# Second layer's attention projections: separate norm chains for query and key/value rows, and the query up-projection taken one weight unit at a time

## The diff under test

- The mean square, root and scaling of the query rows (two token blocks) and of the key/value rows (four) become two chains, each with a root of its own. The six transposes of the normalised query rows stand on TensorE between the two units of the key/value down-projection, the eight of the key/value rows after the second unit of the query up-projection.
- The query up-projection goes unit by unit: for each of the three units, all products with that slice of rows are made, into eight half banks for the plain parts and two banks for the rotated ones, and the unit is given back at once. New `added_product` adds to what the bank has. Two heads share a bank and are copied out in one instruction.
- The high and low parts of the key/value up-projection's two units are made among this work, not after it.
- The transposes of the rotated keys stand after product group 5 of the key/value up-projection's 16, those of the rotated queries after groups 9 and 11; its groups go round the banks in another order (`KV_BANK`).

The diff:

```diff
--- before.py
+++ after.py
@@ -346,7 +346,7 @@
         ckvn = work[:, 768:1792].rearrange("p (b n) -> p b n", b=NB)
         kr2 = work[:, 1792:2304].rearrange("p (b n) -> p b n", b=NB)
         qrt = work[:, 2304:3328].rearrange("p (b n) -> p b n", b=2)
-        rot = work[:, 4096:5120]
+        rot = [work[:, 3328:3840], work[:, 10752:11264]]
         GG = work[:, 4096:6144].rearrange("p (a n) -> p a n", a=2)
         ACC = work[:, 2048:4096].rearrange("p (b n) -> p b n", b=2)
         GGm = work[:, 4096:5120]
@@ -396,7 +396,7 @@
                 gelu_made q_copied kv_copied gn_ms gn_root vn_ready mix_done gated cat_turned
                 cat_high cat_low qk_turned qk_ready qn_ready kn_ready
                 g_done u_done silu_made hid_made fd_high fd_ready
-                c_copied c_turned c_scaled c_high c_ready kr_ready kr_turned kr_copied
+                c_copied cq_normed ckv_normed c_turned c_scaled c_high c_ready kr_ready kr_turned kr_copied
                 qr_done qr_copied qr_ready qr_turned qr_moved qn_done qn_moved kv_done kv_moved
                 logits_done route1 route_exp mask_made pos_done route_ready
                 sel_made gathered selt_done xg_scaled xg_high xg_ready selt_copied
@@ -766,6 +766,7 @@
         fin, fout = rows_of(ffn_w_in[0]), rows_of(ffn_w_out[0])
         wdq, wdkv, wuq, wukv, wo = (rows_of(w[0]) for w in (mla_w_dq, mla_w_dkv, mla_w_uq, mla_w_ukv, mla_w_o))
 
+        KV_BANK = [6, 7, 0, 1, 2, 3] * 2 + [6, 7, 2, 3]
         MLA_W = [4 * CQ] * 2 + [4 * (CKV + CROPE)] * 2 + [1536] * 3 + [2048] * 2 + [2048] * 4
 
         def mla_src(j):
@@ -1087,36 +1088,50 @@
             act.wait_ge(unit_used, N_MLA + 2)
             for b in range(2):
                 act.activation(cqn[:, b, :], PS[:, b, 0:CQ], ACT.Copy).then_inc(s["c_copied"], 1)
-            for j in (4, 5):
-                split_high(act, N_MLA + j, 0, MLA_W[j])
+            split_high(act, N_MLA + 4, 0, MLA_W[4])
+            act.wait_ge(s["gn_ms"], 4)
+            act.activation(sc[:, 96:98], sc[:, 96:98], ACT.Sqrt).then_inc(s["gn_root"], 1)
+
+            def c_upper(k):
+                act.wait_ge(s["c_scaled"], k + 1)
+                dst = cqh[:, k, :] if k < 3 else ckh[:, k - 3, :]
+                act.activation(dst, tmp[:, (k % 2) * 512:(k % 2) * 512 + (256 if k < 3 else 512)], ACT.Copy).then_inc(s["c_high"], 1)
+
+            for k in range(3):
+                c_upper(k)
+            split_high(act, N_MLA + 5, 0, MLA_W[5])
             act.wait_ge(unit_used, N_MLA + 4)
             for b in range(NB):
                 act.activation(ckvn[:, b, :], PS[:, 2 + b, 0:CKV], ACT.Copy).then_inc(s["c_copied"], 1)
                 act.activation(kr2[:, b, 0:CROPE], PS[:, 2 + b, CKV:CKV + CROPE], ACT.Copy).then_inc(s["c_copied"], 1)
-            act.wait_ge(s["gn_ms"], 4)
-            act.activation(sc[:, 96:102], sc[:, 96:102], ACT.Sqrt).then_inc(s["gn_root"], 1)
             split_high(act, N_MLA + 6, 0, MLA_W[6])
-            for k in range(5):
-                act.wait_ge(s["c_scaled"], k + 1)
-                dst = cqh[:, k, :] if k < 3 else ckh[:, k - 3, :]
-                act.activation(dst, tmp[:, (k % 2) * 512:(k % 2) * 512 + (256 if k < 3 else 512)], ACT.Copy).then_inc(s["c_high"], 1)
+            act.wait_ge(s["gn_ms"], 5)
+            act.activation(sc[:, 98:102], sc[:, 98:102], ACT.Sqrt).then_inc(s["gn_root"], 1)
+            for n in range(N_MLA + 7, N_MLA + 9):
+                split_high(act, n, 0, MLA_W[n - N_MLA])
+            for k in range(3, 5):
+                c_upper(k)
             for b in range(2):
                 act.wait_ge(s["qr_done"], b + 1)
                 act.activation(qrt[:, b, :], PS[:, b, :], ACT.Copy).then_inc(s["qr_copied"], 1)
-            for h in range(8):
-                act.wait_ge(*((s["qn_done"], h + 1) if h < 7 else (unit_used, N_MLA + 7)))
-                act.activation(qnT[:, h, :], PS[:, 2 + h % 4, 0:256], ACT.Copy).then_inc(s["qn_moved"], 1)
-            act.wait_ge(s["kr_turned"], 1)
-            act.activation(krT, PS[:, 7, :], ACT.Copy).then_inc(s["kr_copied"], 1)
-            for n in range(N_MLA + 7, N_MLA + 9):
-                split_high(act, n, 0, MLA_W[n - N_MLA])
-            for p in range(4):
-                act.wait_ge(s["qr_turned"], p + 1)
-                act.activation(qrT[:, p, :], PS[:, 6 + p % 2, 0:256], ACT.Copy).then_inc(s["qr_moved"], 1)
+            for i in range(4):
+                act.wait_ge(*((s["qn_done"], i + 1) if i < 3 else (unit_used, N_MLA + 7)))
+                act.activation(qnT[:, 2 * i:2 * i + 2, :].rearrange("p h t -> p (h t)"), PS[:, 2 + i, :], ACT.Copy).then_inc(s["qn_moved"], 1)
+
+            def qr_move(p):
+                act.wait_ge(s["qr_turned"], p // 2 * 2 + 2)
+                act.activation(qrT[:, p, :], PS[:, 5 - p // 2, (p % 2) * 256:(p % 2 + 1) * 256], ACT.Copy).then_inc(s["qr_moved"], 1)
+
             for j in range(16):
                 act.wait_ge(*((s["kv_done"], j + 1) if j < 15 else (unit_used, N_MLA + 9)))
                 dst = knT[:, j, :] if j < 8 else V1[:, (j - 8) // 2, ((j - 8) % 2) * 512:((j - 8) % 2 + 1) * 512]
-                act.activation(dst, PS[:, j % 6, :], ACT.Copy).then_inc(s["kv_moved"], 1)
+                act.activation(dst, PS[:, KV_BANK[j], :], ACT.Copy).then_inc(s["kv_moved"], 1)
+                if j == 5:
+                    act.wait_ge(s["kr_turned"], 1)
+                    act.activation(krT, PS[:, 4, :], ACT.Copy).then_inc(s["kr_copied"], 1)
+                if j in (9, 11):
+                    for p in (j - 9, j - 8):
+                        qr_move(p)
             att_act(act, 1, lambda j: split_high(act, N_MLA + 9 + j))
             act.wait_ge(att[1]["o"], 8)
             act.wait_ge(s["gg_stored"], 32)
@@ -1466,21 +1481,13 @@
             dve.wait_ge(s["c_copied"], 2)
             link(dve.tensor_tensor(tmp[:, 0:768].rearrange("p (b n) -> p b n", b=2), cqn, cqn, ALU.mult))
             link(dve.tensor_reduce(sc[:, 96:98], tmp[:, 0:768].rearrange("p (b n) -> p b n", b=2), AXX, ALU.add))
-            link(dve.tensor_scalar(sc[:, 96:98], sc[:, 96:98], 1.0 / CQ, EPS, ALU.mult, ALU.add))
-            for j in (4, 5):
-                vector_low(dve, N_MLA + j, 0, MLA_W[j])
-            dve.wait_ge(s["c_copied"], 10)
-            link(dve.tensor_tensor(tmp[:, :].rearrange("p (b n) -> p b n", b=NB), ckvn, ckvn, ALU.mult))
-            link(dve.tensor_reduce(sc[:, 98:102], tmp[:, :].rearrange("p (b n) -> p b n", b=NB), AXX, ALU.add))
-            dve.tensor_scalar(sc[:, 98:102], sc[:, 98:102], 1.0 / CKV, EPS, ALU.mult, ALU.add).then_inc(s["gn_ms"], 1)
+            dve.tensor_scalar(sc[:, 96:98], sc[:, 96:98], 1.0 / CQ, EPS, ALU.mult, ALU.add).then_inc(s["gn_ms"], 1)
+            vector_low(dve, N_MLA + 4, 0, MLA_W[4])
             dve.wait_ge(s["gn_root"], 4)
-            link(dve.reciprocal(sc[:, 112:118], sc[:, 96:102]))
+            link(dve.reciprocal(sc[:, 112:114], sc[:, 96:98]))
             for b in range(2):
-                dve.tensor_scalar(cqn[:, b, :], cqn[:, b, :], sc[:, 112 + b:113 + b], None, ALU.mult)
-            for b in range(NB):
-                last = dve.tensor_scalar(ckvn[:, b, :], ckvn[:, b, :], sc[:, 114 + b:115 + b], None, ALU.mult)
-            last.then_inc(s["c_copied"], 1)
-            vector_low(dve, N_MLA + 6, 0, MLA_W[6])
+                last = dve.tensor_scalar(cqn[:, b, :], cqn[:, b, :], sc[:, 112 + b:113 + b], None, ALU.mult)
+            last.then_inc(s["cq_normed"], 1)
 
             def c_lower(k):
                 w = 256 if k < 3 else 512
@@ -1488,28 +1495,48 @@
                 dve.wait_ge(s["c_high"], k + 1)
                 dve.tensor_tensor(d, tmp[:, (k % 2) * 512:(k % 2) * 512 + w], u.bitcast(F32), ALU.subtract).then_inc(s["c_ready"], 1)
 
-            for k in range(5):
+            def c_scale(k):
                 w = 256 if k < 3 else 512
-                dve.wait_ge(s["c_turned"], k + 1)
-                if k >= 2:
-                    dve.wait_ge(s["c_ready"], k - 1)
-                dve.tensor_scalar(tmp[:, (k % 2) * 512:(k % 2) * 512 + w], PS[:, 6 + k % 2, 0:w], vec[:, 48 + k:49 + k], None,
+                src = PS[:, 6 + k // 2, (k % 2) * 256:(k % 2 + 1) * 256] if k < 3 else PS[:, 3 + k, :]
+                dve.wait_ge(s["c_turned"], max(k + 1, 2))
+                dve.tensor_scalar(tmp[:, (k % 2) * 512:(k % 2) * 512 + w], src, vec[:, 48 + k:49 + k], None,
                                   ALU.mult).then_inc(s["c_scaled"], 1)
-                if k:
-                    c_lower(k - 1)
+
+            c_scale(0)
+            c_scale(1)
+            c_lower(0)
+            dve.wait_ge(s["c_ready"], 1)
+            c_scale(2)
+            c_lower(1)
+            c_lower(2)
+            vector_low(dve, N_MLA + 5, 0, MLA_W[5])
+            dve.wait_ge(s["c_copied"], 10)
+            dve.wait_ge(s["c_ready"], 3)
+            link(dve.tensor_tensor(tmp[:, :].rearrange("p (b n) -> p b n", b=NB), ckvn, ckvn, ALU.mult))
```

(126 more changed lines are left out.)

## What the kernel has to compute

```python
def mla_keys_values(h, w_dkv, kv_norm_g, w_ukv, cos, sin):      # h: latent or context rows
    kv_in = h @ w_dkv                                           # 1024 -> 256 + 64
    c_kv = rms_norm(kv_in[..., :C_KV_RANK], kv_norm_g)          # C_KV_RANK = 256
    k_rope = kv_in[..., C_KV_RANK:][:, :, None, :]
    if cos is not None:
        k_rope = apply_rope(k_rope, cos, sin)
    kv = (c_kv @ w_ukv).reshape(bsz, n, C_HEADS, C_NOPE + C_V)  # 256 -> 8 x (128 + 128)
    k_nope, v = kv[..., :C_NOPE], kv[..., C_NOPE:]
    ...

def mla_queries(h, w_dq, q_norm_g, w_uq, cos, sin):             # latent rows only in this layer
    c_q = rms_norm(h @ w_dq, q_norm_g)                          # 1024 -> 384
    q = (c_q @ w_uq).reshape(bsz, n, C_HEADS, C_NOPE + C_ROPE)  # 384 -> 8 x (128 + 64)
    q_nope, q_rope = q[..., :C_NOPE], q[..., C_NOPE:]
    if cos is not None:
        q_rope = apply_rope(q_rope, cos, sin)
    ...

def mixer_mla(...):
    ... o_l = block_attention(q_l, keys, values, scale)
    y_l = o_l.reshape(bsz, n, C_HEADS * C_V) @ w_o
```

## Baseline

| | |
|---|---|
| time, median of 3 runs | 1827.49 us (1827.34 to 1832.23) |
| span of the profiled execution | 1829.6 us |
| TensorE matmul (PE) busy | 1694.4 us, 93% of the span |
| TensorE weight load (PEld) busy | 1169.2 us, 64% |
| VectorE (DVE) busy | 783.2 us, 43% |
| ScalarE (ACT) busy | 662.9 us, 36% |
| GpSimd (POOL) busy | 283.2 us, 15% |
| read from HBM | 468.13 MB, mean 257 GB/s of DMA |
| chain that ended last | PE 73%, DMA 9%, DVE 6%, ACT 5%, POOL 4%, issue 2% |

### Its profile

How to read it: one execution, slowest core, us unless ns; L and a number is a source line. 1 busy time by engine, 2 the same in 40 slices (tenths; PEclk the granted TensorE clock), 3 DMA queues, 4 the chain that set the end, 5 groups by cost and what they waited for, 6 DMA issues and landing times.

```text
span 1829.6 us, 21720 instructions
## 1 busy us (share of the span) xinstructions
PE 1694.4 (93%) x8938; PEld 1169.2 (64%) x8939; DVE 783.2 (43%) x942; ACT 662.9 (36%) x719; POOL 283.2 (15%) x104
## 2 busy tenths in 40 slices
PE   4999798999999988897999999999999999999995
PEld 2676486778878877556665565665755646666662
DVE  2247524222223255255564355553655545444332
ACT  3222424122222253444354343453434433333430
POOL 0100012011010121001221222221212311112110
PEclk8999899999999998998999999999999999999997
DMA  9773721453322223112799999999999999899980
GB/s 382 277 293 143 275 89 52 179 184 96 111 93 86 66 79 115 46 61 101 261 411 409 408 400 371 409 409 404 403 370 409 409 400 384 307 356 356 356 305 24
DMA packets 157910, 470.64 MB, mean 257 GB/s; under 512 B 8457, under 2 KB 34034, under 8 KB 151154
## 3 DMA queue, kind: packets, MB, share of 16 engines
q1 hardware_dynamic: 154610, 463.28, 67.0%
q10 hardware_dynamic: 3200, 5.96, 0.9%
HBM read 468.13 MB, written 1.07 MB: 256 GB/s over the span
## 4 chain that ended last, share of the span: by engine, by line
PE 73%; DMA 9%; DVE 6%; ACT 5%; POOL 4%; issue 2%; SPq 1%; DVEq 0%; ACTq 0%
PE PS L322 15%; PE PS L324 14%; PE PS L323 14%; PE PS L2248 7%; DMA raw<-in_moe_w_in_dram 4%; POOL low L303 4%; ACT high L294 3%; PE PS L2422 3%; PE PS L2263 3%; DVE low L303 2%; DMA ah_behind<-in_moe_w_in_dram 2%; DMA raw<-in_ada_w_dram 2%; PE PS L1842 2%; PE PS L2183 2%; PE PS L2184 2%
## 5 line engine op out<-in xcount | busy, mean ns | idle before, releaser
L303 DVE TENSOR_TENSOR low<-raw,high 128x2048 fp32r<-128x2048 f32 (+3 forms) x171 | 354.8, 2082 | 346.3 <-ACT high L294 346.3
L294 ACT ACTIVATE high<-raw 128x2048 fp32r<-128x2048 f32 (+2 forms) x171 | 322.9, 1892 | 384.7 <-PE PS L324 240.8
L322 PE MATMUL PS<-high,ah 128*128 128x512 f32 (+2 forms) x918 | 368.7, 402 | 28.8 <-DVE low L303 11.9
L323 PE MATMUL PS<-low,ah 128*128 128x512 f32 (+2 forms) x918 | 358.2, 390 | 0.0
L324 PE MATMUL PS<-high,al 128*128 128x512 f32 (+2 forms) x918 | 357.8, 390 | 0.0
L303 POOL TENSOR_TENSOR low<-raw,high 128x1024 fp32r<-128x1024 f32 (+2 forms) x56 | 184.5, 3295 | 1100.6 <-ACT high L294 1086.5
L322 PEld LDWEIGHTS PS<-high,ah 128*128 128x128 f32 x918 | 174.4, 190 | 108.2 <-issue 34.0
L324 PEld LDWEIGHTS PS<-high,al 128*128 128x128 f32 x918 | 174.5, 190 | 36.0
L323 PEld LDWEIGHTS PS<-low,ah 128*128 128x128 f32 x918 | 174.8, 190 | 31.7
L322 PE MATMUL PS<-ah,high 128*128 128x512 f32 (+1 forms) x392 | 152.1, 388 | 2.9 <-issue 2.9
L324 PE MATMUL PS<-ah,low 128*128 128x512 f32 (+1 forms) x392 | 150.8, 385 | 0.0
(11 more groups left out here) (360 smaller groups left out, 1773.2 us busy)
## 6 DMA issues: line engine op xcount, KB each, us to landing
raw<-in_moe_w_in_dram SPq DMA_DIRECT2D x150, 1024.0 KB, 13.7
raw<-in_moe_w_out_dram SPq DMA_DIRECT2D x75, 1024.0 KB, 10.8
raw<-in_ada_w_dram SPq DMA_DIRECT2D x48, 1024.0 KB, 9.0
X<-in_moe_w_in_dram SPq DMA_DIRECT2D x28, 1024.0 KB, 13.8
ah_behind<-in_moe_w_in_dram SPq DMA_DIRECT2D x25, 1024.0 KB, 13.1
raw<-in_ffn_w_in_dram SPq DMA_DIRECT2D x22, 1024.0 KB, 5.1
al_behind<-in_moe_w_in_dram SPq DMA_DIRECT2D x21, 1024.0 KB, 14.0
al_behind<-in_moe_w_out_dram SPq DMA_DIRECT2D x16, 1024.0 KB, 11.2
```

Of the source, the lines that this page charges most:

```text
L294: act.activation(high[n % SPL][:, 0:width], buf[:, 0:width], ACT.Copy).then_inc(high_made, 1)
L303: eng.tensor_tensor(low[n % SPL][:, c0:c1], buf[:, c0:c1], high[n % SPL][:, c0:c1].bitcast(F32), ALU.subtract).then_inc(low_made[n % SPL], 1)
L322: pe.matmul(o, sh, mh, start=start, stop=False)
L323: pe.matmul(o, sh, ml, start=False, stop=False)
```

## On the chip

The kernel now needs 1.1% less time.

The changed kernel takes 1809.14 us (median; 1804.77 to 1810.65) where the kernel before takes 1827.61 us beside it: a ratio of 0.9892, 95% interval 0.9869 to 0.9916. It is faster by about 18.5 us.

The account below looks back on a forecast made before the run. TensorE was taken as bound by a serial chain on other engines. Removing 12.0 + 8.75 + 3.6 = 24.3 us, less 3.9 for transposes and 1.5 of waiting, nets 18.9 us: 1808.6 us, range 1803 to 1815.

Parts of the forecast that it names:

- The two holes: TensorE's stretches ahead of the query and the key/value up-projection products, 12.0 and 8.75 us, both claimed to be removed.
- The slow matmuls behind each hole: After each hole about nine 512-column matmuls lose 0.2 us each: 1.8 us a hole, 3.6 us claimed removed.
- The transposes given back: 26 transposes on TensorE now stand between products and cost 0.15 us each, 3.9 us given back.
- The remaining wait: Ahead of the key/value products TensorE still waits for the low part of unit 8, estimated at 1.5 us.
- The sum: Over the second layer's projections, 24.3 us removed less the 3.9 and 1.5 us given back: net 18.9 us.
- The rest of the program: After the stage, the experts' weight stream starts with TensorE's progress and moves with it, so the 18.9 us is kept.
- the strongest way to no gain: The experts' weight stream sets the end, time returns as waiting for weights, about 1827 us stays; same had chance 0.05.

## Looking back

### Why the prediction was right

The prediction was 1808.6 us, from the kernel before at 1827.5 us; the changed kernel took 1809.1 us. That the two lie 0.5 us apart is closer than the runs (1804.8 to 1810.7 us) can tell; what counts is that its steps hold.

The main cause is that TensorE no longer stands idle between the second layer's projections: two stretches of 20.7 us in all, in which it did 26 transposes and otherwise waited for VectorE and ScalarE, became one wait of 1.75 us. The stage that the change touches, from TensorE's transposition of the gate columns just ahead of the down-projections to the first score product of the attention, went from 82.6 to 62.9 us in the two profiles. The steps of the prediction, one by one:

- **The two holes.** It said that TensorE lost 12.0 us between the down-projections and the first query product, and 8.75 us ahead of the key/value products, and that the change closes both. In the traces these stretches are 11.96 and 8.75 us before, and 0 and 1.75 us after. The 26 transposes now stand among products.
- **The slow matmuls behind each hole.** It put 1.8 us on each, 3.6 in all. The query products took 14.54 us before and 12.78 after (13.66 less 0.88 for eight transposes among them), the key/value products 24.69 before and 22.82 after (24.14 less 1.32 for twelve): 1.76 and 1.87 us. Filling the waits of the kernel before with matmuls whose results nobody reads took 1.9 us from the stage, all of it behind the second hole; for the first the size rests on the steps of the products, since the fill did not keep the clock up there.
- **The transposes given back.** It took 0.15 us each from four that had taken 0.60, 3.9 us in all. Counted by how much later the products behind them step on, they took 0.11 us each (0.66 for six, 0.88 for eight, three times 0.44 for twelve), 2.9 us. This is the one term that was clearly mis-sized, by 1.0 us: the price was read from the length of a row of four transposes, whose end includes the tail of the last one. The changed kernel shows the same 0.60 for four, though the next product starts 0.35 us behind their start (and then steps by 0.32 instead of 0.23):

```profile
725.11 0.60 PE L2144 MATMUL PS<-K,work 128*128 128x128 f32 x4
725.46 0.48 PE L322 MATMUL PS<-ah,high 128*128 128x512 f32 x1
```

- **The remaining wait.** An estimate of 1.5 us for the low part of the second key/value unit; it measured 1.75.
- **The sum.** 20.71 + 3.63 - 2.86 - 1.75 = 19.7 us, against 18.9 forecast; the stage became 19.8 us shorter. The slow matmuls are sized here as differences of the same stretches, so that this sum closes is bookkeeping and no test of its own.
- **The rest of the program.** It said that the experts' weight stream starts with TensorE's progress and moves with it; the strongest way to no gain was that the stream's end stays where it was. From the first score product to the end the eight profiled kernels took 1061.4 to 1065.9 us, while their stages went from 62.9 to 83.2 us. What the stage gains arrives at the end, and nothing is handed back.

What the prediction did not say, and the runs showed: the three parts of the change (two norm chains for one; the query units used and given back one by one, with the key/value units' parts made under them; the transposes of the rotated parts among later products) are not three independent gains. With the norms put back into one chain the stage was 10.9 us longer than after the change; with the rotated parts put back ahead of the key/value products, 7.4 us; with the three query units used together, 17.1 us (in the better of two orders of VectorE's work). These add up to 35.4 us where the whole change brought 19.8. The same runs, read from the kernel before, with the sum of TensorE's waits in the stage (without 0.7 us ahead of the attention, which all have):

| parts of the change in the kernel | stage | shorter than before | TensorE's waits | ratio of the times |
|---|---|---|---|---|
| none | 82.6 us | | 15.0 us | |
| units one by one | 83.2 us | -0.6 us | 15.6 us | 1.0004 (0.9990 to 1.0019) |
| separate chains, later rotated parts (better of the two orders) | 80.0 us | 2.6 us | 14.4 us | 0.9992 (0.9979 to 1.0005) |
| units one by one, later rotated parts | 73.8 us | 8.8 us | 10.1 us | 0.9949 (0.9932 to 0.9965) |
| units one by one, separate chains | 70.3 us | 12.3 us | 7.8 us | 0.9937 (0.9912 to 0.9961) |
| all three | 62.9 us | 19.8 us | 1.75 us | 0.9892 (0.9869 to 0.9916) |

So the units given back one by one gain nothing alone, but the other two need them: without them those two bring 2.6 us together, and the time shows no gain; with them the separate chains bring 12.9 us, the later rotated parts 9.4 us, and both 20.3 us, nearly the sum. Separate chains alone and later rotated parts alone were not run.

The traces show how. In the kernel before, TensorE did not wait for VectorE's rotation, which had ended at 726.7 us, while the transposes of the rotated rows began at 731.96. The second hole was the making of the key/value units' parts, which could begin only when the three query units were given back. ScalarE made the high parts first and copied the transposed rows out behind them, so TensorE waited 3.2 us for a free bank; then it stood 2.9 us, until VectorE's low parts ended at 740.6. The rows, of ScalarE and of TensorE:

```profile
733.09 3.70 ACT L294 ACTIVATE high<-raw 128x2048 fp32r<-128x2048 f32 x2
737.12 0.71 PE L2090 MATMUL PS<-K,work 128*128 128x128 f32 x4 [3.21 <-ACT X L1115]
```

Giving the units back early takes this away, but it also puts the key/value units' low parts ahead of the rotation on VectorE. With one chain and the rotated parts ahead, the rotation then ended only at 741.8 us and TensorE, done with the query products, waited 3.9 and 3.4 us for it, besides the 6.8 us for the scaled rows: one pair of waits had replaced another. Moving the transposes of the rotated parts behind later products takes the new wait away. With the units used together, the query rows are ready early, but TensorE stands 6.3 us for the third unit's low part, which VectorE makes behind the mean square of the key/value rows, and 8.1 us for the key/value units' parts, whose slots come free only when the last query product is done.

The last wait has a cause of its own, argued from traces and not tried: in the changed kernel the two subtractions for the key/value rows' low part took 1.58 us in the mean (2.49 the first, 0.68 the second), where they took 0.69 before. The first number behind the bar is the busy time in us, the second the mean of one in ns, before and then after:

```profile
L1489 DVE TENSOR_TENSOR al<-tmp,ah 128x512 fp32r<-128x512 f32 x2 | 1.4, 686 | 0.1
```

```profile
L1496 DVE TENSOR_TENSOR al<-tmp,ah 128x512 fp32r<-128x512 f32 x2 | 3.1, 1581 | 0.2 <-ACT ah L1098 0.2
```

```profile
712.50 3.08 DVE L1496 TENSOR_TENSOR al<-tmp,ah 128x512 fp32r<-128x512 f32 x2 [0.20 <-ACT ah L1098]
712.03 2.41 POOL L303 TENSOR_TENSOR low<-raw,high 128x1024 fp32r<-128x1024 f32 x1 [11.38 <-ACT high L294]
```

The last row is GpSimd's: it began its half of the second key/value unit at 712.03, VectorE began its subtractions at 712.50, and the first of them ended only after GpSimd had ended at 714.44. The 1.8 us so lost is as long as the wait of 1.75 us that is left. With the norms in one chain the same came again: GpSimd began at 726.10, VectorE at 726.57, the first subtraction took 2.48 us, and TensorE waited 1.77 us. The Trainium skill, on its page "SBUF — State Buffer" (section "Who interferes with whom"), says that a VectorE instruction with two inputs in SBUF contends with a GpSimd instruction that reads SBUF, that the port pair which they share is an exclusive lock, and that the order of issue decides which of them is blocked; these rows agree.

### What to carry to other kernels

When the chain of waits shows an engine idle between two stages, list what each of its waits ends on before pricing them, and ask which new wait a changed order makes. Here the waits ended on VectorE's scaling of the rows, on ScalarE's copies behind the late units' high parts, and on VectorE's low parts; taking the units' parts early alone gained nothing, because the rotation then came late. Of three parts, one was the condition of the others: two parts without it gained at most 2.6 us, with it either of the two brought the gain to 8.8 or 12.3 us, and all three to 19.8. So a part that gains nothing alone can still be the one that the gain needs; runs with pairs of parts show it, and runs with single parts don't. Price a hole as its length plus the slow matmuls behind it (here 1.8 us each time), less the work in it that must still be done somewhere, at its price among other work (a transpose 0.11 us). And give a shared slot back as soon as its last reader is done: the units' slots decided when the next stage's weights could be prepared.

### What the runs showed of the hardware

- In the kernel before, the granted clock was 0.58 in 11.96 us with only fourteen transposes, and 0.85 in 8.75 us with only twelve. Behind each of these the first matmuls of 512 columns stepped by 0.43 us, eight or so in a row, then by 0.23; the two steps are those of the two clock levels, 1.2 and 2.4 GHz. Behind the wait of 1.75 us in the changed kernel, at a granted clock of 1.00, the first step was 0.30 and the next ones 0.23 us. The Trainium skill, on its page "TensorE: Matmul & The Clock Gate" (section "Wait — 56ns, not 53.3ns?"), gives 426.7 and 215.7 ns for 512 columns at the two levels: the slow step agrees, and the fast one here is longer, 0.23 us.
- Filling the waits of the kernel before with matmuls kept the fast level in one place of two. Where the last nine of 24 fillers ended 0.85 us ahead of the products, the granted clock was 1.00 and the steps 0.23 us. Where 26 fillers were followed by fourteen transposes, with waits of 0.9, 1.4 and 0.5 us around them, the granted clock was 0.85 and the slow steps came all the same. The two places differ in more than one thing; which of them decided isn't shown.
- VectorE's subtraction for a low part of 1024 columns took 3.37 us when it started while GpSimd was at its own half (736.87 to 739.52 us in the kernel before), and 1.21 us when it did not; for 2048 columns 4.43 us (from 727.01, GpSimd from 726.62 to 729.30) against 2.29 us. The four rows, from the kernel before, the changed one, the one with the units together, and again the changed one:

```profile
L303 DVE TENSOR_TENSOR low<-raw,high 128x1024 fp32r<-128x1024 f32 x1 | 3.4, 3371 | 0.0
```

```profile
L303 DVE TENSOR_TENSOR low<-raw,high 128x1024 fp32r<-128x1024 f32 x1 | 1.2, 1212 | 0.0
```

```profile
L303 DVE TENSOR_TENSOR low<-raw,high 128x2048 fp32r<-128x2048 f32 x1 | 4.4, 4427 | 0.0
```

```profile
L303 DVE TENSOR_TENSOR low<-raw,high 128x2048 fp32r<-128x2048 f32 x1 | 2.3, 2289 | 0.0
```

- The eight profiled executions reached the stage at 676.5 to 685.9 us, although all kernels are alike up to there. In the two that were compared the granted clock from 220 to 240 us was 0.74 before the change and 1.00 after it. A single pair of spans (here 26.6 us apart) can thus be off by several us, and a stage cut at the same events is the better measure of a small change.
